# Another split of tile 0's and 1's expert work over attention, scan and merge of the second pass

### What is the reference?

```python
def peer(h, w_peer_q, peer_keys1, peer_keys2, peer_u, peer_v):
    q = (x @ w_peer_q).reshape(nt, 8, 2, 128)
    v1, i1 = top_k(q[:, :, 0] . keys1, 16)          # per token and head
    v2, i2 = top_k(q[:, :, 1] . keys2, 16)
    sc, sel = top_k(v1[..., :, None] + v2[..., None, :], 16)
    eidx = take(i1 * 128 + i2, sel)                 # 8 heads x 16 experts of 16384
    gate = softmax(sc)
    act = gelu(einsum('thkd,td->thk', peer_u[eidx], x))
    return einsum('thk,thkd->td', gate * act, peer_v[eidx])
```

### Which lines change?

Two of four constants: how many of the 104 steps have been taken before the attention (`PRE`), by its end (`ATT_SIDE`), by the scan's end (`SSD_SIDE`), and the mark by which all are.

```diff
-PRE, ATT_SIDE, SSD_SIDE, SIDE_END = 12, 42, 78, 66
+PRE, ATT_SIDE, SSD_SIDE, SIDE_END = 12, 47, 81, 66
```

### What did one profiled run look like?

The page is one execution under the profiler, slowest core; times in us unless marked ns, Lnnn a source line. Parts: engine busy times, 40 slices in busy tenths (PEclk is TensorE's granted clock), DMA queues, the critical chain, the costliest instruction groups (busy, mean ns, idle before and its releaser), DMA issues.

```text
span 2641.1 us, 24264 instructions
## 1 busy us (share of the span) xinstructions
PE 1889.2 (72%) x8506; PEld 1135.6 (43%) x8506; DVE 1472.7 (56%) x3330; ACT 484.3 (18%) x1292; POOL 1174.7 (44%) x1179
## 2 busy tenths in 40 slices
PE   7988999989989997778886868995113134433776
PEld 3445676668665555655553635563001001100212
DVE  3444377751148778778777553122799976653001
ACT  1223265531020222223121100111000100001011
POOL 1102011200015435433667666456366677777672
PEclk9999799989999996888887879998556566656888
DMA  5645455544449777756989999999999999999994
GB/s 214 215 165 170 152 191 192 198 152 151 168 160 376 273 267 281 292 205 223 378 344 364 392 350 404 371 412 399 327 371 376 357 407 409 409 410 408 403 397 186
DMA packets 189865, 786.90 MB, mean 298 GB/s; under 512 B 22160, under 2 KB 26576, under 8 KB 178480
## 3 DMA queue, kind: packets, MB, share of 16 engines
q0 software_dynamic: 161152, 588.44, 58.7%
q1 hardware_dynamic: 17424, 174.24, 17.1%
q10 hardware_dynamic: 11168, 22.66, 2.3%
HBM read 757.67 MB, written 27.59 MB: 297 GB/s over the span
## 4 chain that ended last, share of the span: by engine, by line
PE 35%; DVE 19%; POOL 13%; DMA 11%; issue 6%; ACT 3%; ACTq 0%; POOLq 0%; DVEq 0%
PE bank L2638 15%; POOL mem L1527 13%; DVE mem L2445 8%; DMA mem<-in_peer_v,mem 5%; DMA mem<-in_peer_u,mem 5%; PE bank L796 4%; PE bank L2905 3%; PE bank L2658 3%; PE bank L2819 2%; PE pair L2951 2%; DVE mem L2093 1%; PE bank L849 1%; PE pair L2715 1%; PE bank L814 1%; DMA head_out<-mem 1%
## 5 line engine op out<-in xcount | busy, mean ns | idle before, releaser
L1527 POOL DMA_INDIRECT mem<-in_peer_u,mem x520 | 566.7, 1090 | 654.5 <-DVE mem L2445 312.6
L2905 PE MATMUL bank<-mem 128*32 128x512 f32 x2048 | 342.3, 803 | 538.1 <-DMA mem<-in_peer_v,mem 538.1
L1527 POOL DMA_INDIRECT mem<-in_peer_v,mem x520 | 522.7, 1005 | 271.3 <-issue 143.4
L2638 PE MATMUL bank<-mem 128*128 128x256 f32 (+1 forms) x2624 | 608.7, 393 | 19.6 <-DVE mem L2111 11.9
L2638 PEld LDWEIGHTS bank<-mem 128*128 128x128 f32 x2624 | 509.2, 196 | 127.8 <-issue 27.8
L2905 PEld LDWEIGHTS bank<-mem 128*32 128x32 f32 x2048 | 72.6, 131 | 760.5 <-issue 760.1
L2445 DVE CUSTOM_DVE_ANT_0 mem<-mem,pair 128x1024 f32<-128x1024 f32 x256 | 301.7, 1218 | 169.5 <-DMA mem<-in_peer_u,mem 168.5
L2445 DVE CUSTOM_DVE_ANT_1 mem<-mem 128x1024 f32<-128x1024 f32 x256 | 302.2, 1222 | 105.8 <-DMA mem<-in_peer_u,mem 103.8
L796 PE MATMUL bank<-mem 128*128 128x512 f32 x576 | 264.1, 616 | 1.8 <-DVE mem L679 0.8
L796 PEld LDWEIGHTS bank<-mem 128*128 128x128 f32 x576 | 113.4, 201 | 141.2 <-issue 140.0
L2658 PE MATMUL bank<-mem 128*128 128x512 f32 x256 | 114.2, 599 | 0.0
(11 more groups left out here) (342 smaller groups left out, 2212.8 us busy)
## 6 DMA issues: line engine op xcount, KB each, us to landing
mem<-in_stream SPq DMA_DIRECT2D x74, 2048.0 KB, 9.3
mem<-in_peer_u,mem POOLq DMA_INDIRECT x520, 8.2
mem<-in_peer_v,mem POOLq DMA_INDIRECT x520, 10.6
mem<-in_cache POOLq DMA_DIRECT2D x32, 256.0 KB, 5.1
mem<-in_state_ssm POOLq DMA_DIRECT2D x16, 512.0 KB, 5.5
mem<-bc_spill POOLq DMA_DIRECT2D x8, 1024.0 KB, 5.1
out_ssm_sample<-mem POOLq DMA_DIRECT2D x16, 512.0 KB, 5.0
out_kv<-mem ACTq DMA_DIRECT2D x9, 512.0 KB, 10.1
```

What stands on the lines that cost most here:

```text
L1527: nc.gpsimd.indirect_dma_start(buf, None, ins[table], bass.IndirectOffsetOnAxis(idx, 0)).then_inc(arrived, 16)
L2638: last = nc.tensor.matmul(out[:, cols], w[:, width * k + P * t:width * k + P * t + P], src[:, k, cols], start=(k == 0), stop=(k == n_k - 1))
L2905: last = nc.tensor.matmul(acc[half][32 * j:32 * j + 32, :], wide[(group // 4) % 2][:, at:at + 32], row_buf[ROWS["v", i][0]][:, 512 * half: ...
```

### What were the times without the change?

| | us |
|---|---|
| median of 3 runs | 2649.46 (2642.31 to 2652.99) |
| profiled execution, its own time | 2642.93 |
| its span | 2641.1 |
| PE busy | 1889.2 (72%) |
| DVE busy | 1472.7 (56%) |
| POOL busy | 1174.7 (44%) |
| DMA | 786.90 MB, mean 298 GB/s |

### What was expected?

The prediction took the DMA engines to bound the kernel from about 1300 us on. 22 us less by the gathers' lead, 8 more by the attention, a quarter of the relief lost to TensorE: about 9 us faster, 2640 us, range 2617 to 2662.

### Did it help?

New time over old: 0.986, so faster.

| | before | after |
|---|---|---|
| median of 4 runs, us | 2646.72 | 2610.33 (2604.20 to 2613.53) |
| ratio of the times, 95% interval | | 0.986 (0.9838 to 0.9882) |
| profiled execution's own time, us | 2642.93 | 2613.53 |
| its span, us | 2641.1 | 2611.7 |

The account below looks back on a forecast made before the run.

Parts of the forecast that it names:

- the scan's term: Scan: with two steps fewer it gives back about 4 us of the attention's growth, at its beginning.
- the DMA engines bound the kernel from about 1300 us on, and had room before: Scan to end of pass 1: DMA share 0.97 to 0.99; before, 0.72 in the attention, 0.53 at 1140 to 1220 us.
- 16 gathers ahead relieve the full stretch by at most 22 us: Saturated stretch: 8 u and 8 v gathers ahead at mark 45, 1.4 us each, relieve it by up to 22 us.
- the attention's growth of 12 us, less 4 us given back, adds 8 us at the end: Attention: grows 12 us, partly hidden at 900 to 1000 us; the scan gives about 4 back, so 8 us more.
- work in the attention costs time: Attention: three dots steps take 15 us, the other two a few us; what lands at 1000 to 1060 us counts fully.
- The sum: Whole kernel: 22 us less, 8 more, a quarter of the relief lost to TensorE: about 9 us faster, 2640 us.
- the two steps fewer in the scan give only about 4 us: Beginning of the scan: two steps fewer give back about 4 us of the attention's 12 us growth.
- steps leaving the merge give nothing themselves: Merge: steps leaving it give nothing themselves, as VectorE is busy only 48 of 212 us there.
- `v` gathers and `v` groups begin sooner: From the attention on: v gathers and v groups can begin three to four marks sooner.
- a quarter of the relief is lost to TensorE's own pace: Merge: TensorE, busy 192 of 212 us, caps the gain at 20 us; a quarter of the 22 us relief is lost.

### Why was the prediction wrong?

The main cause of the measured 36 us is that five steps of expert work stand in the attention and not in the scan. With this part alone the kernel took 2614.2 us, 32 us less than before. It works in two ways. The larger one is the lead: `u` gathers are consumed earlier, so that the next ones are issued earlier. Two pairs of kernels differ in it while the scan's VectorE work is held. With 31 steps in the scan, five steps in the attention and not in the merge gave 22.5 us (2636.7 to 2614.2 us). With 275 us of VectorE work in the scan and 23 steps in the merge, five steps in the attention and sums of constants in their place in the scan gave 25.2 us (2652.0 to 2626.8 us). Both already contain what the longer attention costs. The smaller one is the lighter scan: moving five steps from the scan to the merge gave 10 us by itself (2636.7 us against 2646.9).

The prediction had it that the gain lies in the stretch where the DMA engines are full, at most 22 us, and that the scan gives only about 4 us for its two steps fewer. The step that failed is the scan's term. By stage, in us from the first dots product on, one execution of each kernel (kernels with the same steps in the attention differ by up to 6 us there, so differences of that size say nothing):

| kernel | ahead of the scan | scan | merge and head | gathers issued by the scan's end |
|---|---|---|---|---|
| before (30 steps in the attention, 36 in the scan, 26 in the merge) | 320.6 | 328.9 | 378.0 | 265 |
| the whole change (35, 34, 23) | 328.5 | 296.1 | 365.7 | 281 |
| attention part alone (35, 31, 26) | 332.8 | 297.5 | 371.9 | 272 |
| five steps from scan to merge (30, 31, 31) | 325.2 | 298.8 | 396.9 | 244 |
| three steps from merge to scan (30, 39, 23) | 318.9 | 346.8 | 367.3 | 281 |
| the whole change with 24 us of sums in the scan | 332.4 | 311.6 | 365.9 | 281 |

The scan became 33 us shorter and not 4. VectorE was busy 12 us less in it (263 to 251 us, the two steps) and idle 21 us less (66 to 45 us). What follows the scan tells how many gathers were left: the more had been issued by the scan's end, the shorter it was, from 396.9 us at 244 to about 366 us at 281. So a lighter scan alone is paid back in the merge (30 us shorter, then 19 us longer), and with the lead it is not.

- That the DMA engines bound the kernel from about 1300 us on, and had room before: this held for the merge and what follows, and for the scan only in part. Before the change the scan ended at 1438 us, with a DMA share of 0.79 over its length, and the merge began there, with 0.98. The waits of 1300 to 1660 us that were taken for the scan's were mostly the merge's: VectorE waited 21.5 us for `u` gathers in the scan and 73.2 us in what follows, and after the change 14.0 and 71.8. By the Trainium skill, Perfetto Trace Analysis, section Optimization Strategy (under Identifying Performance Opportunities), a kernel whose most-contended engine changes over time may gain when those regimes are interleaved. This trace agrees: the DMA share was 0.52 in the 80 us that begin 352 us after the first dots product and 1.00 behind pass 1, and after the change it was 0.73 in those 80 us.
- That 16 gathers ahead relieve the full stretch by at most 22 us: the 16 was right, 281 gathers issued by the scan's end where it was 265. What follows the scan became 12 us shorter. The larger part came in the scan, and most of it ahead of 1300 us, where the full stretch was taken to begin: the 1705th projection product came 519 us after the first dots product before the change and 501 us after. Counted at equal time and not at equal place, the lead was 27 gathers at 512 us (183 and 210 POOL instructions), and 27 gathers of 0.52 MB at 387 GB/s are 37 us, just what pass 1 lost. But this sum doesn't carry over: with three steps moved from the merge to the scan the count rose by 9 and the kernel became 6 us slower, and with five moved from the scan to the merge it fell by 7 and the kernel became 10 us faster. The count is in part a result of the faster scan.
- That the attention's growth of 12 us, less 4 us given back, adds 8 us at the end: the growth was there, 8 us at the attention's last product, but it was gone within 130 us, when the 1557th projection product came 409 us after the first dots product in both traces. VectorE's waits for ScalarE and TensorE in the 160 us that begin 352 us after the first dots product (L2111 and L2163) fell from 21.9 us to 6.0. Waits of VectorE in those 160 us, before and then after (us in total, times, longest):

```profile
DVE mem L2111 <- ACT mem L1632: 12.5, 2, 6.6
DVE mem L2163 <- PE pair L2715: 9.4, 3, 5.8
```

```profile
DVE mem L2111 <- ACT mem L1632: 5.0, 2, 3.4
DVE mem L2163 <- PE pair L2715: 1.0, 1, 1.0
```

- That work in the attention costs time: this held for work that asks for no gather. 24 us of sums there cost 11 us. The sum counted this cost and the lead as if they stood apart; in time, the lead already contains it.
- That the two steps fewer in the scan give only about 4 us: too low for what stands in the scan in general. 24 us of sums in it cost 16.5 us, 0.69 us per us; five steps fewer gave 10 us although the lead shrank. So the scan is paced by VectorE as well as by the DMA engines, and I had put nearly the whole of it down to the DMAs.
- That steps leaving the merge give nothing themselves: this held in the total, and not by stage. With the three steps moved from the merge to the scan and the attention left as it was, what follows the scan was 11 us shorter, the scan 18 us longer, and the kernel 6 us slower (2652.0 us). Beside the attention part they moved the time from 2614.2 to 2610.3 us, within the intervals of both.
- That `v` gathers and `v` groups begin sooner: they did, the first by 40 us, the second by 43. The gain doesn't hang on the earlier copy of the turned indices: with this copy put two marks later the first `v` gather waited 10.2 us for it, but the time was 2606.9 us, no worse. The `v` gathers stand in GpSimd's list behind `u` gathers, and those wait for dots products.
- That a quarter of the relief is lost to TensorE's own pace: behind the scan more than that may have been lost. 16 gathers fewer, 22 us by their transport, shortened it by 12 us, and its DMA share fell from 0.98 to 0.95. TensorE was busy 180 of the last 188 us of pass 1. That it is TensorE which limits there is argued and not tested.

Left open: how the 36 us split exactly between lead and scan load. The kernel with five steps moved from the scan to the merge also leaves two `v` groups more behind pass 1, and each constant changes the load and the lead together. Why the lead shortens a heavy scan (346.8 to 311.6 us at 275 us of VectorE work) and not a light one (298.8 and 297.5 us with 31 steps) is open too.

### What carries over to other kernels?

Where a late stretch is full of DMA and an early one is not, count how many transfers are still to be issued when the late stretch begins: this went with that stretch's length here (378 us with 215 left before tile 2's, 366 us with 199). It doesn't give the gain in the stretches ahead of it; there ask what the moved work costs the engine that paces them, and find the stages' bounds in the trace before sharing waits out among them. Work moved forward that lets transfers start paid for itself here even where it lengthened its stage, while the same time of other work there didn't. When one list of transfers is issued in order, look for the consumer that holds its head back, here the dots products, before moving the producer of an index further down.

### What did the runs show of the hardware?

- VectorE work of the same length has different prices by stage: 24 us of sums cost 10.9 us in the attention of the kernel before and 16.5 us in the scan of the kernel after, where the DMA engines' share was 0.84 to 0.86.
- The granted clock of TensorE in the 160 us that begin 352 us after the first dots product rose from a mean of 0.88 to 0.94 of full speed, as its busy time there rose from 129 to 140 us; for the kernel with the scan lighter by five steps it was 0.93 at 134 us. Over the whole scan it rose from 0.85 to 0.90, and TensorE was busy 253 and 243 us. The clock is a mixture of its two levels, 1.2 and 2.4 GHz. It may be that closing waits in front of TensorE gave a little of it back; no run tests that, and with 24 us of sums in the changed kernel's scan the 160 us had 0.91 at 128 us busy.
- When the DMA engines were full, behind pass 1 (a share of 1.00), GpSimd was busy only 533 of 784 us and spent another 148 us in gaps of at most 0.9 us between gathers, so it is the moving of the rows that binds there and not the issue of their gathers. The Trainium skill, Perfetto Trace Analysis, section What "DMA-bound" means, tells these two apart by whether the issuing engine's track is solid, and by that rule the trace agrees. The row of before, from the end of pass 1 on:

```profile
1816.00:2600.00 784.00, 307.16 (x1397) 81.12 (x1396) 464.38 (x1105) 48.04 (x83) 533.41 (x561) 0.65 1.00 390
```
